# A new order of the steps in four plans of a hybrid SSD + gMLP layer, and the store of the finished rows issued by SyncE

**Profiler page.** The page is one execution under the profiler, slowest core; times in us unless marked ns, Lnnn a source line. Parts: engine busy times, 40 slices in busy tenths (PEclk is TensorE's granted clock), DMA queues, the critical chain, the costliest instruction groups (busy, mean ns, idle before and its releaser), DMA issues.

```text
span 1491.7 us, 32450 instructions; the slowest of 8 cores (1481.2 to 1491.7 us)
## 1 busy us (share of the span) xinstructions
PE 1311.0 (88%) x11138; PEld 935.8 (63%) x11138; DVE 950.5 (64%) x1946; ACT 831.1 (56%) x1441; POOL 674.7 (45%) x499
## 2 busy tenths in 40 slices
PE   3764999998998999989987799999999999999765
PEld 1443666776776777667765466666666666666532
DVE  0154666786787778777854456677666766676533
ACT  1244564656765676666554356655666566656531
POOL 0312241344443434334231436666656675666374
PEclk9866899999999999999998799999999999999898
DMA  6997121434343122112222512122222121122013
GB/s 189 220 185 186 71 72 44 114 86 107 107 114 100 72 86 91 53 72 79 79 72 69 146 52 82 47 86 85 86 72 85 58 86 59 71 85 79 30 67 113
DMA packets 71497, 136.41 MB, mean 91 GB/s; under 512 B 9213, under 2 KB 44039, under 8 KB 71327
## 3 DMA queue, kind: packets, MB, share of 16 engines
q1 hardware_dynamic: 51935, 98.01, 19.4%
q0 software_dynamic: 19392, 36.21, 11.2%
HBM read 116.83 MB, written 34.19 MB: 101 GB/s over the span
## 4 chain that ended last, share of the span: by engine, by line
PE 59%; DVE 11%; issue 10%; ACT 8%; POOL 8%; DMA 4%; SPq 1%; ACTq 0%; DVEq 0%; POOLq 0%
PE psX L1078 16%; PE psO L1279 14%; PE psG L1036 9%; PE psO L1102 6%; DVE acc L1621 5%; POOL EW L971 2%; DVE tmpo L1832 2%; POOL xs L879 2%; DMA wx<-w_in 2%; ACT EW L1520 2%; PE psG L1049 2%; PE psG L1152 2%; ACT xs L1333 1%; PE psG L1244 1%; ACT hT L1360 1%
## 5 line engine op out<-in xcount | busy, mean ns | idle before, releaser
L1621 DVE SCALAR_TENSOR_TENSOR acc<-psX,smallc,acc 128x256 f32<-128x256 f32 (+1 forms) x1056 | 433.3, 472 | 96.8 <-ACT acc L1384 94.8
L1078 PE MATMUL psX<-hT,wx 128*128 128x259 bf16 (+1 forms) x2816 | 351.0, 279 | 19.7 <-DVE acc L1621 17.7
L1078 PEld LDWEIGHTS psX<-hT,wx 128*128 128x128 bf16 x2816 | 272.0, 99 | 80.0 <-issue 26.8
L1384 ACT ACTIVATE acc<-psX,smallc 128x256 f32<-128x256 f32 (+1 forms) x352 | 193.3, 561 | 135.9 <-PE psX L1078 134.8
L971 POOL TENSOR_TENSOR EW<-EW,mCBT 128x1024 bf16<-128x1024 bf16 x58 | 122.6, 2124 | 178.5 <-ACT EW L1520 178.5
L864 POOL TENSOR_TENSOR small<-small,smallc 128x2 f32<-128x2 f32 (+1 forms) x33 | 23.0, 698 | 283.6 <-DVE small L1561 283.6
L1406 ACT ACTIVATE bufA<-acc 128x512 bf16<-128x512 f32 (+1 forms) x132 | 81.9, 625 | 92.2 <-DVE acc L1621 91.0
L1036 PE MATMUL psG<-hM,wg 128*128 128x256 bf16 (+1 forms) x960 | 113.6, 273 | 19.6 <-DVE bufC L1666 12.2
L1036 PE MATMUL psG<-hM,wu 128*128 128x256 bf16 (+1 forms) x960 | 111.1, 269 | 13.1 <-ACT hT L1360 8.4
L879 POOL TENSOR_TENSOR xs<-xin,small 128x1024 bf16<-128x1024 f32 x63 | 118.0, 1893 | 2.9
L1279 PE MATMUL psO<-wout,gC 128*128 128x512 bf16 x464 | 113.2, 388 | 4.4 <-DVE tmpo L1832 4.4
(11 more groups left out here) (187 smaller groups left out, 2165.1 us busy)
## 6 DMA issues: line engine op xcount, KB each, us to landing
xin<-xq SPq DMA_DIRECT2D x64, 512.0 KB, 4.2
res<-xq SPq DMA_DIRECT2D x28, 512.0 KB, 4.8
yc<-res POOLq DMA_DIRECT2D x28, 512.0 KB, 4.1
ada<-w_ada SPq DMA_DIRECT2D x8, 1024.0 KB, 11.4
ht_scr<-hM SPq DMA_DIRECT2D x14, 512.0 KB, 2.9
gc_scr<-bufC SPq DMA_DIRECT2D x14, 512.0 KB, 3.1
hT<-ht_scr SPq DMA_DIRECT2D x14, 512.0 KB, 4.2
gC<-gc_scr SPq DMA_DIRECT2D x14, 512.0 KB, 3.8
```

What stands on the lines that cost most here:

```text
L1078: r = e.matmul(dst, lhsT=wx[:, kc, (2 * t + c) * 128:(2 * t + c + 1) * 128], rhs=hT[g % 2][:, kc, 4:132] if g == nf + nm else hT[g % 2][:, ...
L1384: e.activation(out=dst, in_=src, func=AF.Identity, scale=cw[:, i, 3:4], bias=cb[:, i:i + 1]).then_inc(acc_full, 1)
L1621: op = e.scalar_tensor_tensor(out=dst, in0=src, scalar=cw[:, i, k:k + 1], in1=dst, op0=ALU.mult, op1=ALU.add)
```

**Starting point.**

| | value |
|---|---|
| median of three runs | 1494.33 us |
| profiled execution, its own time | 1493.22 us |
| span of the profiled core (core 7, the slowest) | 1491.7 us |
| spans of the odd cores 1, 3, 5, 7 | 1489.8, 1490.2, 1489.5, 1491.7 us |
| spans of the even cores 0, 2, 4, 6 | 1483.2, 1482.2, 1482.3, 1481.2 us |
| TensorE (PE) busy, core 7 | 1311.0 us, 88% |
| VectorE (DVE) | 950.5 us, 64% |
| ScalarE (ACT) | 831.1 us, 56% |
| GpSimd (POOL) | 674.7 us, 45% |
| chain of waits that ended last | PE 59%, DVE 11%, issue 10%, ACT 8%, POOL 8%, DMA 4% |

**Computes.**

```python
h = rms_norm(x, g_pre) * (1 + scale[:, None]) + shift[:, None]
z, xbc, dt_raw, u, v, gt = jnp.split(h @ w_in, [i1, i2, i3, i4, i5], axis=-1)
xbc, conv_new = causal_conv(xbc, conv_prev, conv_w, conv_b)       # width 4, then SiLU
xs, bm, cm = jnp.split(xbc, [SSD_WIDTH, SSD_WIDTH + SSD_GROUPS * SSD_STATE], axis=-1)
dt = jax.nn.softplus(dt_raw + dt_bias)
y, ssm_new = ssd_scan(xs, dt, -jnp.exp(a_log), bm, cm, ssm_prev)   # chunked scan
ssd_out = (y + d_skip[:, None] * xs).reshape(bsz, L, SSD_WIDTH) * jax.nn.silu(z)
v_n = layer_norm(v, g_v, beta_v)
gmlp_out = jax.nn.silu(gt) * u * gmlp_spatial(v_n, w_s, b_s)
mix = jnp.concatenate([ssd_out, gmlp_out], axis=-1) @ w_out
out = x + gate[:, None] * rms_norm(mix, g_post)
```

**Modification.** New strings for ALONE, LAST, HALF0, HALF1 and END: the same steps in another order. In the two halves, among others, the taps tp.2 now stand ahead of oe, sg.0 ahead of mz, sg.1 ahead of ms, and xb.0 and tb are placed anew. The store of the finished rows (from res to yc or ysm) moves from GpSimd's program to SyncE's, where it stands in the order of the plan behind a wait for the sum. One wait is added to xa in the block at the change of parts, since acc1 holds the mask segsel until the last cu has read it. ALONE, of the even cores only, is cut below.

```diff
--- before.py
+++ after.py
@@ -49,37 +49,37 @@
 ALONE = """
-sq.M.1 rv.M.1 v.0.0 vs.0.0 mx.-1.1 me.-1.1 g.0.0 ge.0.0 xb.0.0 xa.0.0 u.0.0 ue.0.0 tp.0.0 sl.0.0 xs.M.1 vn.0.0 g.0.1
...
+sq.M.1 rv.M.1 xb.0.0 g.0.0 v.0.0 ge.0.0 u.0.0 mx.-1.1 xa.0.0 tp.0.0 xs.M.1 xb.0.1 g.0.1 sl.0.0 xa.0.1 vs.0.0 ue.0.0
...
 """.split()

 LAST = """
-g.0.0 ge.0.0 mx.-1.1 me.-1.1 wss hl.1 hc.0 sq.M.1 v.0.0 rv.M.1 u.0.0 vs.0.0 ue.0.0 xs.M.1 dt.0 vn.0.0 dq.0 g.0.1 ge.0.1
-dp.0 u.0.1 ue.0.1 cu.0 ce.0 tr.M.1.0 ev.M.1.0 v.0.1 tr.M.1.1 ev.M.1.1 g.0.2 ge.0.2 vs.0.1 u.0.2 ue.0.2 mx.0.0 vn.0.1
-dt.1 dq.1 g.0.3 ge.0.3 dp.1 u.0.3 ue.0.3 me.0.0 v.1.0 mx.0.1 vs.1.0 me.0.1 cu.1 ce.1 g.1.0 ge.1.0 xb.0.0 xa.0.0 vn.1.0
-u.1.0 ue.1.0 z.0.0 ze.0.0 tp.0.0 g.1.1 ge.1.1 sl.0.0 xb.0.1 xa.0.1 u.1.1 ue.1.1 z.0.1 ze.0.1 tp.0.1 g.1.2 ge.1.2 xb.0.2
-xa.0.2 u.1.2 ue.1.2 sl.0.1 mx.1.0 g.1.3 ge.1.3 tp.0.2 z.0.2 ze.0.2 u.1.3 ue.1.3 me.1.0 z.0.3 ze.0.3 sl.0.2
+g.0.0 ge.0.0 mx.-1.1 me.-1.1 wss hl.1 hc.0 sq.M.1 rv.M.1 xs.M.1 v.0.0 vs.0.0 u.0.0 ue.0.0 vn.0.0 g.0.1 ge.0.1 dt.0 dq.0
+u.0.1 ue.0.1 tr.M.1.0 dp.0 ev.M.1.0 tr.M.1.1 v.0.1 mx.0.0 ev.M.1.1 cu.0 ce.0 dt.1 dq.1 g.0.2 ge.0.2 u.0.2 g.0.3 u.0.3
+vs.0.1 vn.0.1 ue.0.2 ge.0.3 ue.0.3 v.1.0 dp.1 me.0.0 vs.1.0 cu.1 xb.0.0 xa.0.0 tp.0.0 ce.1 g.1.0 ge.1.0 u.1.0 xb.0.1
+ue.1.0 vn.1.0 z.0.0 g.1.1 z.0.1 ze.0.0 u.1.1 ge.1.1 mx.0.1 g.1.2 ue.1.1 me.0.1 u.1.2 g.1.3 ze.0.1 u.1.3 sl.0.0 mx.1.0
+ge.1.2 xa.0.1 ue.1.2 ge.1.3 tp.0.1 xb.0.2 xa.0.2 sl.0.1 z.0.2 ze.0.2 ue.1.3 me.1.0 tp.0.2 sl.0.2 z.0.3 ze.0.3
 """.split()
 HALF0 = """
-tp.0 hd sc.0 lx tb bt xb.0 xa.0 o.0 tx sl.0 o.1 sc.1 em.0 mc hc xb.1 xa.1 cb o.2 tp.1 sc.2 sls mz sg.0 ew.0 shd zs o.3
-ms sg.1 ew.1 em.1 hu oe m2 sl.1 gg tp.2 ye.0 xb.2 xa.2 z.0 ze.0 gl ym.0 z.1 ze.1 ye.1 ym.1 sl.2
+hd tp.0 sc.0 xb.0 lx xa.0 sl.0 tb bt o.0 tx o.1 sc.1 em.0 mc xb.1 xa.1 tp.1 hc cb o.2 sc.2 sg.0 ew.0 sls mz shd o.3 sg.1
+ew.1 zs ms hu tp.2 xb.2 xa.2 em.1 z.0 oe ye.0 ym.0 ze.0 gg m2 z.1 ze.1 ye.1 ym.1 sl.1 sl.2 gl
 """.split()
 HALF1 = """
-tp.0 hd sc.0 lx tb bt xb.0 xa.0 o.0 tx sl.0 o.1 sc.1 em.0 mc hc xb.1 xa.1 cb o.2 tp.1 sc.2 sls mz sg.0 ew.0 shd zs o.3
-ms sg.1 ew.1 em.1 hu oe m2 sl.1 gg tp.2 ye.0 xb.2 xa.2 z.0 ze.0 gl ym.0 z.1 ze.1 ye.1 ym.1 sl.2
+hd tp.0 sc.0 lx tb xb.0 tx bt xa.0 sl.0 o.0 o.1 sc.1 em.0 mc cb xb.1 xa.1 tp.1 hc o.2 sc.2 sg.0 sls mz ew.0 shd o.3 zs
+gl ms sg.1 ew.1 em.1 hu tp.2 xb.2 xa.2 z.0 oe sl.1 ye.0 ze.0 z.1 ze.1 ym.0 sl.2 m2 gg ye.1 ym.1
 """.split()
 END = """
-tx.0.0 lx.0.0 o.-1.1.0 mz.0.0 tb.0.0 bt.0.0 cb.0.0 mc.0.0 zs.0.0 sg.0.0.0 ew.0.0.0 em.0.0.0 o.-1.1.1 sg.0.0.1 ew.0.0.1
-em.0.0.1 o.-1.1.2 o.-1.1.3 ym.0.0.0 ye.0.0.0 oe.-1.1 ym.0.0.1 ye.0.0.1 o.0.0.0 o.0.0.1 o.0.0.2 o.0.0.3 ms.0.0 oe.0.0
+tx.0.0 lx.0.0 cb.0.0 o.-1.1.0 mz.0.0 tb.0.0 bt.0.0 mc.0.0 zs.0.0 o.-1.1.1 sg.0.0.0 ew.0.0.0 em.0.0.0 o.-1.1.2 sg.0.0.1
+o.-1.1.3 ew.0.0.1 em.0.0.1 oe.-1.1 ym.0.0.0 ye.0.0.0 ym.0.0.1 ye.0.0.1 o.0.0.0 o.0.0.1 o.0.0.2 o.0.0.3 ms.0.0 oe.0.0
 hu.0.0
 """.split()
 
@@ -802,6 +802,12 @@
                         if m > 2:
                             e.wait_ge(d_y[m % 2], 16 * ((m - 1) // 2))
                         e.dma_start(out=res[m % 2][:], in_=src[row:row + 128, :]).then_inc(d_res[m % 2], 16)
+                    elif kind == "oe":
+                        _, s, j = step
+                        m = o_no(s, j)
+                        dst, row = (ysm, 0) if s == nm else (yc, s * 256 + j * 128)
+                        e.wait_ge(res_sum, m)
+                        e.dma_start(out=dst[row:row + 128, :], in_=res[m % 2][:]).then_inc(d_y[m % 2], 16)
                     elif kind == "sl" and step == ("sl", nf + nm - 1, 5):
                         e.wait_ge(convp_done, 12)
                         e.dma_start(out=convp_o, in_=cvp[:]).then_inc(d_out, 16)
@@ -981,14 +987,11 @@
                     elif kind == "oe":
                         _, s, j = step
                         m = o_no(s, j)
-                        dst, row = (ysm, 0) if s == nm else (yc, s * 256 + j * 128)
                         e.wait_ge(var2, m)
                         e.tensor_tensor(out=small[:, 26:27], in0=small[:, 25:26], in1=mhalf, op=ALU.pow).then_inc(rstd2, 1)
                         e.wait_ge(d_res[m % 2], 16 * ((m + 1) // 2))
                         e.wait_ge(o_free, o_use[("o", s, j)])
                         e.tensor_tensor(out=res[m % 2][:], in0=res[m % 2][:], in1=tmpo[:], op=ALU.add).then_inc(res_sum, 1)
-                        e.wait_ge(res_sum, m)
-                        e.dma_start(out=dst[row:row + 128, :], in_=res[m % 2][:]).then_inc(d_y[m % 2], 16)
 
             def prev_chunk(s, j):
                 return (s, 0) if j == 1 else (s - 1, 1)
@@ -1364,6 +1367,9 @@
                         _, g, t = step
                         m = N["xb"][("xb", g, t)]
                         bank = psXO[x_bank[("xb", g, t)]]
+                        if g == nf + 1 and m % 2:
+                            b_, n_ = g_use[last_cu]
+                            e.wait_ge(g_full[b_], n_)
                         if m > 2:
                             e.wait_ge(conv_out, m - 2)
                         for c in range(2):
```

More of the change, by code:

```diff
@@ L51 @@
 ALONE = """
-sq.M.1 rv.M.1 v.0.0 vs.0.0 mx.-1.1 me.-1.1 g.0.0 ge.0.0 xb.0.0 xa.0.0 u.0.0 ue.0.0 tp.0.0 sl.0.0 xs.M.1 vn.0.0 g.0.1
-ge.0.1 xb.0.1 xa.0.1 u.0.1 ue.0.1 tp.0.1 sl.0.1 tr.M.1.0 ev.M.1.0 xb.0.4 xa.0.4 v.0.1 tp.0.4 sl.0.4 tr.M.1.1 ev.M.1.1
-dt.0 dq.0 vs.0.1 dp.0 xb.0.5 xa.0.5 tp.0.5 g.0.2 ge.0.2 sl.0.5 xb.0.2 xa.0.2 u.0.2 ue.0.2 tp.0.2 sl.0.2 vn.0.1 cu.0 ce.0
-g.0.3 ge.0.3 xb.0.3 xa.0.3 u.0.3 ue.0.3 tp.0.3 sl.0.3 gt.0 mx.0.0 me.0.0 wl hl
+sq.M.1 rv.M.1 xb.0.0 g.0.0 v.0.0 ge.0.0 u.0.0 mx.-1.1 xa.0.0 tp.0.0 xs.M.1 xb.0.1 g.0.1 sl.0.0 xa.0.1 vs.0.0 ue.0.0
@@ L56 @@
+vn.0.0 u.0.1 ge.0.1 tp.0.1 xb.0.4 sl.0.1 me.-1.1 xa.0.4 ue.0.1 tr.M.1.0 ev.M.1.0 tr.M.1.1 tp.0.4 sl.0.4 v.0.1 ev.M.1.1
+dt.0 dq.0 xb.0.5 xa.0.5 tp.0.5 vs.0.1 g.0.2 u.0.2 dp.0 ge.0.2 ue.0.2 xb.0.2 xa.0.2 hl vn.0.1 sl.0.5 g.0.3 mx.0.0 u.0.3
+tp.0.2 ge.0.3 ue.0.3 me.0.0 cu.0 ce.0 xb.0.3 xa.0.3 tp.0.3 sl.0.2 wl gt.0 sl.0.3
 """.split()
 LAST = """
-g.0.0 ge.0.0 mx.-1.1 me.-1.1 wss hl.1 hc.0 sq.M.1 v.0.0 rv.M.1 u.0.0 vs.0.0 ue.0.0 xs.M.1 dt.0 vn.0.0 dq.0 g.0.1 ge.0.1
-dp.0 u.0.1 ue.0.1 cu.0 ce.0 tr.M.1.0 ev.M.1.0 v.0.1 tr.M.1.1 ev.M.1.1 g.0.2 ge.0.2 vs.0.1 u.0.2 ue.0.2 mx.0.0 vn.0.1
```

**Predicted.** The prediction took the odd cores to set the time, bound by TensorE in part 2. Gains of 4 + 1 + 1.5 = 6.5 us from 1494.3 us gave 1487.8 us, predicted as 1488 us, range 1479 to 1496 us.

**After the run.** Run time went down by 2.3%.

The changed kernel takes 1459.3 us (1458.85, 1459.28 and 1460.39 us), the kernel before on the same chip 1494.0 us (four runs, 1492.5 to 1495.5): a ratio of 0.9769 with a 95% interval of 0.975 to 0.9788, 34.7 us less.

A forecast was written before the change was run, and what follows sets the result against it.

The forecast's parts named there:

- the main mechanism it named: Part 2: VectorE stood at oe ahead of taps tp.2, so the next xb matmul waited, 16.0 us over 28 times.
- The even cores and ALONE: Part 1, even cores: odd cores end 7 to 10 us later, so ALONE pays nothing if it costs less than that.
- The steady halves: Part 2: tp.2 ahead of oe removes most of the xb matmul's wait for the taps; 4 us counted.
- the supposed maximum: Part 2, 850 to 1400 us: TensorE busy 98.2 of 100 us, so new halves save at most about 10 us.
- a return of the wait elsewhere: Part 2: part of the removed wait comes back as stretched matmuls or at another step; 4 us counted.
- Change of parts, last iteration and END: TensorE idles 5.2 of 45 us and 14.5 of 50 us; denser order there and in END gives perhaps 1.5 us.
- The store: Off GpSimd, worth nothing in the steady stretch; at the end, ahead of M, it gives 1 us.
- The way to the other side: Part 2: psO and psQ free later, 0.4 us in each of 27 halves, near 1499 us; slower by over 0.2%: 0.14.

**Why the prediction was wrong.**

The prediction said 1488 us with a range of 1479 to 1496 us; measured were 1459.3 us. The direction was right, and the main mechanism it named is there, but two terms of its sum were far too small (4 us for the steady halves, which gave 12.5; 1.5 us for the change of parts, the last iteration and the end, which gave 21.7), and the 1 us for the store was nothing. The main cause of the outcome is the new order of steps, which took waits of TensorE (PE) off that stood behind other engines' own orders, in two places of about equal weight on the odd cores: with the order of the two halves of part 2 put back the kernel took 1475.7 us (16.4 us lost again), with the order at the change of parts put back it took 1475.1 us (15.8 us lost again). Together they are 32.2 of the 34.7 us.

- **The even cores and ALONE, the new order of their part 1, pay nothing.** Right: they end some 75 us earlier than before, and the slowest core is an odd one as before.
- **The steady halves: at most 10 us, 4 counted.** This step failed twice. The wait of the next xb (the matmuls of the convolution) for the taps that VectorE computes from the one before, while VectorE stood at oe (the end of the output projection), was named rightly: moving the taps of the third convolution tile ahead of oe on ScalarE and VectorE, and nothing else, brought the kernel before from 1494.8 to 1479.4 us. But the ceiling was read from PE's busy share (98.2%), and busy time is not work. By start times the stall was 0.49 us per half where the idle column has 0.33 (0.40 and 0.26), because the records of short matmuls reach 0.16 us into the gap. The 24 steady halves gave 12.5 us, 2.5 more than the supposed maximum for 850 to 1400 us. That maximum was also taken from one of the fullest 100 us: over all of 850 to 1400 us the same column has 12.7 us of idle time. And the prediction gave away more than half of its 10 us to a return of the wait elsewhere; no run shows any: PE is busy for 99.96 of 100 us now, and GpSimd and VectorE had the slack for the later oe (60.2 and 72.0 of 100 us busy).
  By the Trainium skill, Perfetto Trace Analysis, section Identifying the Most-Contended Engine, matmul busy share is not a good measure of how close PE is to its limit; this trace agrees, with the same 4130 matmuls of the 24 steady halves on record for 497.9 us before and 493.5 us after. By the Trainium skill, TensorE: Matmul & The Clock Gate, sections Single matmul latency and Wait — 56ns, not 53.3ns?, one matmul of 128 columns at 2.4 GHz takes (398 + 128) / 2.4 = 219 ns alone and follows the one before after 55.6 ns; the records here say 219 ns too, and eight in a row start 56 ns apart.
- **Change of parts, last iteration and END: 1.5 us for all three.** This is the term that failed most: 14.0, 5.8 and 1.9 us. The prediction saw 5.2 us of idle in 45 and 14.5 in 50 and took less than a tenth of it, without looking at what the idle time waited for. The stretch 805 to 850 us, with 14.3 us of idle time, was not counted at all. At the change of parts the traces show a block in VectorE's own order: two loads in a row (4.4 and 4.0 us of wait) ahead of an eviction for which PE stood 6.9 us. A second one, in ScalarE's order, stood for the last store of part 1, and PE for 3.1 us behind it. The new order has 0.5 us left of the second and none of the first, and in all PE's idle time there fell from 20.3 to 9.3 us; another 2.9 us are busy time, at a mean granted clock of 0.90 instead of 0.85. Moving the blocking step alone behind its first neighbours halved the first wait (6.3 to 3.3 us on the same core) and made no difference in the time that can be told (ratio 1.0004, 0.9976 to 1.0033), so most of the gain needs the rest of the new order there. How it divides among its moves stays open. Of the 15.8 us that came back with the old order some 3 us are no gain over the kernel before: behind the old change of parts the new halves took 105.2 us to the second mz, the old ones 101.5 us on the same core. In the last iteration it was GpSimd's 7.5 us of state products in front of the product that PE waited for: starting the first exponentials ahead of mz, the product with the state, cut that wait from 4.4 to 1.1 us and, beside the move of the taps, the iteration from 61.4 to 57.3 us; 2.7 us of this is idle time of PE.
- **The store: 1 us in the end.** In the changed kernel it is 0: with the store back on GpSimd the kernel took 1458.8 us and the steady halves the same 452.5 us for 22. TensorE's wait of 2.07 us for GpSimd's product M at the end is gone, but the new order of the end has taken it away, not the store: with the store back on GpSimd TensorE has eight matmuls of the output projection to do meanwhile and does not wait, and the way from the 28th mz to the end is no longer (45.6 us against 46.3 us on the same core). What the store alone would give with the old order of the end was not tried. That SyncE had room for the store is borne out: the changed kernel is no slower with it.
- **The way to the other side: oe and ye, later behind the taps, free PE's banks later and cost 0.4 us per half.** It did not happen: the move of the taps ahead of oe, measured alone, made the kernel 15.4 us faster, and PE was idle for only 0.3 us in 24 steady halves.

The end was not put back by itself, but the runs separate it. From the 28th mz to the end the odd cores took 44.9 to 46.3 us in every profiled kernel with the new order of the end, also with the old halves (45.8 to 46.3 us) or with the store on GpSimd (45.3 to 45.6 us), and 47.4 to 49.6 us in every one with the old order. About 0.1 us of the 1.9 us is the cut itself: two short matmuls, 56 ns each, now stand ahead of the 28th mz.

**What to carry to other kernels.**

Measure a stall of TensorE from start to start of its instructions, in a place where the work is the same, and not by its busy share: short matmuls are on record longer than they hold the engine, and a share of 98% hid a gain of 2.5% (464.0 to 452.5 us for 22 halves). Where idle time stands in a window of a profile, follow it to the step that another engine does first in its own order. Here two loads in front of a short eviction cost TensorE 6.9 us and a GpSimd run of 7.5 us in front of a product 4.4 us, and a new order, with the same work, took most of both off. Judge each move of a bundle by putting it back alone: here one move of two steps carried 15 us, a move of a single step at the change of parts no gain that can be told, and the one that looked most like a change of mechanism, the store, carried nothing.

**What the runs showed that was not expected.**

- A stall once per half, 0.26 or 0.40 us in the idle column and 0.42 or 0.56 us by start times, was worth 12 us over 24 halves: the record of the matmuls before it hid a third of it.
- The changed order is not the best of its pieces: with only the two moves (taps ahead of oe, sg.0 and ew.0 ahead of mz) steady halves take 20.42 us each, with the changed strings 20.57 us (20.42 and 20.72 in turn). These halves were not tried together with the new order at the change of parts.
- The odd cores of one execution differ, and the clock is a part of it: after the change cores 1 and 7 end at 1448.9 and 1450.8 us, 3 and 5 at 1455.7 and 1457.3 us. At the second mz core 7 is already 4.6 us ahead of core 5 (855.30 against 859.91 us), of which 2.2 us stem from part 1 (first v at 769.5 and 771.7 us). Between the first and the second mz both do 157 matmuls and are idle for 2.0 and 2.1 us, but core 7 is busy for 25.2 us at a mean granted clock of 0.82 and core 5 for 28.1 us at 0.72. It is not a matter of which core: in another run of the changed kernel core 3 ended first of the odd ones (1449.8 us) and core 1 last (1458.8 us).
